# Attention probabilities scaled by their reciprocal sums within the transposition, as products with a diagonal matrix

## The diff under test

GpSimd no longer scales the probabilities. VectorE makes, for each unit, a 128x128 diagonal matrix of the reciprocals (the identity times the column of reciprocals), in one of four buffers, after a wait for its own reciprocal. TensorE's transpositions become products of the unscaled block, as weights, with that diagonal, so that what comes out is transposed and scaled at once. The wait of the transpositions is for the diagonal.

```diff
+            dg = sb("diag_r", [128, 4, 128], F32, st)
+            r_ok = sem("r_ok", st)
-            s_mm, sm_ok, p_exp, rr_ok, pn_ok = [...]
+            s_mm, sm_ok, p_exp, rr_ok = [...]
                 def turn(dst, u, b):
-                    return pe.transpose(dst, pb[:, u % U % 4, 128 * b:128 * b + 128], ident[:, :])
+                    return pe.matmul(dst, pb[:, u % U % 4, 128 * b:128 * b + 128], dg[:, u % 4, :], start=True, stop=True)
                 def turn_local(i, u):
-                    pe.wait_ge(pn_ok, unit_at(i, u + 1))
+                    pe.wait_ge(rr_ok, unit_at(i, u + 1))
...
-                        pe.wait_ge(pn_ok, unit_at(i, 2 * g + half + 1))
+                        pe.wait_ge(rr_ok, unit_at(i, 2 * g + half + 1))
...
-                def norm(i, u):
-                    p = pb[:, u % U % 4, 0:width(u)]
-                    pool.wait_ge(rr_ok, unit_at(i, u + 1))
-                    pool.sem_inc(turn, 1)
-                    pool.tensor_scalar(p, p, stat[:, u % 4, 2:3], 1.0, ALU.mult, ALU.mult).then_inc(pn_ok, 1)
...
                 def recip(i, u):
                     q = stat[:, u % 4, :]
                     dve.wait_ge(p_exp, unit_at(i, u + 1))
-                    dve.reciprocal(q[:, 2:3], q[:, 1:2]).then_inc(rr_ok, 1)
+                    dve.reciprocal(q[:, 2:3], q[:, 1:2]).then_inc(r_ok, 1)
+                    dve.wait_ge(r_ok, unit_at(i, u + 1))
+                    dve.tensor_scalar(dg[:, u % 4, :], ident[:, :], q[:, 2:3], 1.0, ALU.mult, ALU.mult).then_inc(rr_ok, 1)
```

More of the change, by code:

```diff
@@ L1927, in hyena_natten_step @@
             v_in = [sem(f"v_in{n}", st) for n in range(8)]
+            r_ok = sem("r_ok", st)
             m_in, mk_ok, bm_ok, turn, turn_v = [sem(n, st) for n in ("m_in", "mk_ok", "bm_ok", "turn", "turn_v")]
-            s_mm, sm_ok, p_exp, rr_ok, pn_ok = [sem(n, st) for n in ("s_mm", "sm_ok", "p_exp", "rr_ok", "pn_ok")]
+            s_mm, sm_ok, p_exp, rr_ok = [sem(n, st) for n in ("s_mm", "sm_ok", "p_exp", "rr_ok")]
             tl_mm, tc_mm, hl_ok, hc_ok, ll_ok, lc_ok, pv_mm, oh_ok, ol_ok = [
@@ L2222, in prologue @@
                         bias_mask(0, u)
-                    norm(0, 0)
                     bias_mask(0, 3)
-                    norm(0, 1)
                 def step(i, g, last):
@@ L2230, in step @@
                             bias_mask(i, 2 * g + 4 + half)
-                        if scored(g, last):
-                            norm(i, 2 * g + 2 + half)
                 run(pool, prologue, step)
```

## The computation

```python
s_loc = einsum('bhrjqd,bhrjkd->bhrjqk', qb, kg) + bias
s_loc = where(valid, s_loc, -inf)
s_ctx = einsum('bhrjqd,bhkd->bhrjqk', qb, k_ctx)
p = softmax(concatenate([s_loc, s_ctx], axis=-1), axis=-1)
o = einsum(..., p[..., :nk], vg) + einsum(..., p[..., nk:], v_ctx)
```

## Where the time went without the edit

| | |
|---|---|
| time, median of 3 runs | 3832.96 us (3830.51 to 3836.11) |
| the profiled execution | 3835.01 us, span 3833.2 us |
| granted TensorE clock, mean of the span | 0.974 of full |
| attention stage in the trace | about 2358 to 2722 us |
| busy over the span: PE, DVE, ACT, POOL | 94%, 40%, 27%, 32% |

### Profiler output for the unedited kernel

The page is one execution under the profiler, slowest core; times in us unless marked ns, Lnnn a source line. Parts: engine busy times, 40 slices in busy tenths (PEclk is TensorE's granted clock), DMA queues, the critical chain, the costliest instruction groups (busy, mean ns, idle before and its releaser), DMA issues. The chain is left out here.

```text
span 3833.2 us, 47327 instructions
## 1 busy us (share of the span) xinstructions
PE 3599.0 (94%) x19244; PEld 3066.8 (80%) x19244; DVE 1515.4 (40%) x2472; ACT 1034.0 (27%) x1552; POOL 1229.6 (32%) x815
## 2 busy tenths in 40 slices
PE   8999998889999999999979996999899999999997
PEld 7788887667788888888858876888778888888886
DVE  2765553454434443344440013777331122211116
ACT  1441211132511111111242213777434111111113
POOL 1531113533522222222351212666253222222223
PEclk9999999899999999999989998999999999999998
DMA  3253324754122222222243436777211111111111
GB/s 117 94 171 111 106 88 159 241 170 149 45 66 67 81 68 72 66 66 66 72 146 134 150 124 177 172 180 178 88 34 33 39 39 39 39 34 39 39 39 61
DMA packets 178567, 369.58 MB, mean 96 GB/s; under 512 B 17048, under 2 KB 102552, under 8 KB 176697
## 3 DMA queue, kind: packets, MB, share of 16 engines
q1 hardware_dynamic: 172920, 356.21, 29.2%
q10 hardware_dynamic: 5440, 10.49, 0.9%
HBM read 286.93 MB, written 79.69 MB: 96 GB/s over the span
## 5 line engine op out<-in xcount | busy, mean ns | idle before, releaser
L147 POOL TENSOR_TENSOR w_lo<-w_raw,w_hi 128x1024 fp32r<-128x1024 f32 x210 | 505.6, 2408 | 1513.7 <-ACT w_hi L141 1513.7
L155 PE MATMUL ps_r<-a_hi,w_hi 128*128 128x512 f32 (+1 forms) x2112 | 539.3, 358 | 13.0 <-POOL a_lo L1440 10.6
L155 PE MATMUL ps_r<-a_hi,w_lo 128*128 128x512 f32 (+1 forms) x2112 | 535.8, 357 | 0.0
L155 PE MATMUL ps_r<-a_lo,w_hi 128*128 128x512 f32 (+1 forms) x2112 | 535.6, 357 | 0.0
L141 ACT ACTIVATE w_hi<-w_raw 128x1024 fp32r<-128x1024 f32 (+1 forms) x217 | 225.2, 1038 | 1024.9 <-PE ps_r L155 442.3
L155 PEld LDWEIGHTS ps_r<-a_hi,w_hi 128*128 128x128 f32 x2112 | 350.9, 188 | 84.0 <-POOL a_lo L1440 18.2
L155 PEld LDWEIGHTS ps_r<-a_hi,w_lo 128*128 128x128 f32 x2112 | 350.8, 188 | 62.5
L155 PEld LDWEIGHTS ps_r<-a_lo,w_hi 128*128 128x128 f32 x2112 | 350.9, 188 | 62.4 <-issue 1.0
L1632 DVE TENSOR_TENSOR hid_l<-hid_l,ps_r 128x1280 f32<-128x1280 f32 x44 | 65.5, 1488 | 843.0 <-PE ps_r L155 843.0
L1652 DVE SCALAR_TENSOR_TENSOR x_t_l<-ps_r,mod,x_t_l 128x1024 f32<-128x1024 f32 (+1 forms) x288 | 241.4, 880 | 266.0 <-PE ps_r L155 266.0
L1480 POOL TENSOR_TENSOR hid_lo_l<-hid_l,hid_hi_l 128x1280 fp32r<-128x1280 f32 x42 | 134.6, 3205 | 490.7 <-ACT hid_hi_l L1382 490.7
(11 more groups left out here) (232 smaller groups left out, 6517.7 us busy)
## 6 DMA issues: line engine op xcount, KB each, us to landing
w_raw<-in_w_all SPq DMA_DIRECT2D x213, 512.0 KB, 3.6
ada_w_l<-in_ada_t SPq DMA_DIRECT2D x59, 512.0 KB, 3.6
q_hl<-q_d SPq DMA_DIRECT2D x64, 320.0 KB, 5.9
v_hl<-v_d SPq DMA_DIRECT2D x128, 128.0 KB, 2.9
t_tail_f<-in_ada_t SPq DMA_DIRECT2D x24, 512.0 KB, 4.1
k_hl<-k_d SPq DMA_DIRECT2D x32, 384.0 KB, 8.8
spec<-gout_f SPq DMA_DIRECT2D x80, 128.0 KB, 2.1
g_spec_c<-spec ACTq DMA_DIRECT2D x20, 512.0 KB, 5.3
```

Of the source, the lines that this page charges most:

```text
L147: pool.tensor_tensor(wl[:, s, 0:width], raw[:, s, 0:width], wh[:, s, 0:width].bitcast(F32), ALU.subtract).then_inc(w_split, 1)
L155: last = pe.matmul(out[:, c0:c1], w[:, c % 2, blk * 128:blk * 128 + 128], x[:, c0:c1], start=start and b == 0 and term == 0, stop=stop and ...
```

## Timing with the edit

Change in run time: +1.2%.

The kernel became slower: 3882.06 us (median of 4, 3879.67 to 3885.68) against 3834.53 us for the kernel before in the same comparison, a ratio of 1.0122 with a 95% interval of 1.0107 to 1.0137. The forecast was 3898 us, range 3868 to 3925, slower.

What follows compares the result with a forecast made beforehand. TensorE was taken to set the attention stage's pace (busy 45.75 of 50 us). Products add 84 us, waits give back 18 us: +66 us, the stage growing from about 364 to 430 us; predicted 3898 us, range 3868 to 3925.

Steps and rivals of the forecast that it cites:

- the cost: Attention stage, TensorE: a plain f32 product takes 0.23 us, 0.12 us more than a transposition; 704 times, 84 us.
- the gain: Attention stage, TensorE: 18 us counted from the 21.6 + 0.8 us of waits that GpSimd's link ended.
- The price: TensorE's plain f32 product: two records, 0.225 us each at 256 columns in the layer norm; half, 0.115 us, at 128.
- The reason given for the gain: Link ahead of TensorE's transpositions: about 0.8 us of GpSimd's scaling replaced by a VectorE operation of some 0.2 us.
- The diagonal: New VectorE operation per unit, some 0.2 us; 160 take some 35 us with their wait, under TensorE's longer stage.
- The strongest way to the other side: TensorE's diagonal product streams in one record at 0.11 us, only waits go: about 3813 us; faster by over 0.2%: chance 0.04.

## Afterwards

### Why the prediction came out: the right direction, the cost right, the gain wrong in size and in reason

The kernel became 48 us slower because TensorE, which sets the pace of the attention stage, got some 82 us of work more, and only 38 us of this fell into pauses that it had before.

**The main cause: the plain f32 product costs TensorE twice what a transposition does, on the engine that sets the pace.** The forecast put 84 us on 704 products in place of 704 transpositions, 0.12 us more each. Issuing every product twice made the stage 154.0 us longer (0.219 us each), adding the old transposition made it 71.5 us longer (0.102 us each); the difference is 82.5 us, or 87.3 us by the median times of the two runs. This step was right: 384 and 320 transpositions, one record each, became 768 and 640 records.

Part of the hit was luck. The price came from another plain f32 product of the kernel, which shows as two records with a weight load each, 0.225 us apart at 256 columns; half of that, rounded up, was taken for 128 columns (unrounded, 0.1125 us a record, it makes 81 us), and 0.111 us was found. But the columns do not set the time of so short a record. In the kernel before, at full granted clock, the layer norm's sums are plain f32 products of 2 columns each (line 1164), and they are 0.11 us a record as well. Two records of a split product with 512 columns stand above them (start us, us):

```profile
971.21 0.40 PE L1188 MATMUL ps_r<-a_hi,w_hi 128*128 128x512 f32 x1
971.45 0.39 PE L1188 MATMUL ps_r<-a_lo,w_hi 128*128 128x512 f32 x1
...
1011.43 0.97 PEld L1164 LDWEIGHTS ps_x<-meanw,sum_xx_l 128*128 128x128 f32 x8
...
1012.33 0.30 PEld L1166 LDWEIGHTS ps_x<-sum_x_l,meanw 128*128 128x128 f32 x2
```

Eight records take 0.90 us (1011.43 to 1012.33), 0.11 us each. Halving would have gone wrong below 128 columns.

The Trainium skill, "FP8 and Floating Point Precision", section "TensorE Precision Notes", says that true FP32 takes four passes through the array. At 256 columns the trace agrees: a plain product is two records, and each takes 0.225 us, about as long as one record of a split product with 512 columns (0.24 us, the first two lines above). At 128 columns, where 2 columns take as long, no run here shows the passes.

**The gain was mis-sized: 18 us forecast, 38 us found.** The forecast took the waits that TensorE's rows name on GpSimd, 21.6 + 0.8 us, as nearly all that could be won. But the modelled duration of a matmul (273 ns at a spacing of some 110) covers short pauses, and other waits in the stage were left out. Weight loads show it better: before, they were missing for 41.9 us of the stage, after it for 3.5 us. With that the sum closes: 82.5 - 38.4 = 44.1 us, where the stage grew by 43.0 us. With its own 18 us the forecast's sum was +66 us for a measured +48 us: the direction was safe because the cost is more than twice the gain, and the time stayed in the range because the range was wide enough for a gain twice as large.

**The reason given for the gain was wrong.** The forecast won it from a shorter link: 0.8 us of GpSimd's scaling out, 0.2 us of VectorE in. With the products alone, and GpSimd's scaling left as it was, the kernel took 3889 us against 3838 us, as slow as with the whole change, and TensorE's waits for GpSimd fell from 22 us to 1.4 us all the same; weight loads were missing for 408.5 - 402.7 = 5.8 us of the stage there, where it had been 41.9. The pauses went because TensorE's own order of work got longer than the chain of a unit. The new link did not shorten anything by itself: with the old transposition and VectorE's diagonal in place of GpSimd's scaling (the probabilities stay unscaled) the kernel took 3845.6 us against 3838.4 us, a ratio of 1.0014 (0.9998 to 1.0029). Once the products are there, having VectorE's diagonal in place of GpSimd's scaling is worth nothing that these runs can tell from zero (ratios of 1.0122 with it and 1.0135 without it to the kernel before).

**The diagonal was underrated: 0.2 us forecast, 0.55 us on the mean.** With their wait the 160 operations were put at 35 us, and they took 87.5 us: 0.29 us each, but 0.95 us where GpSimd's operation on mask and bias was running. It was rightly called harmless to the changed kernel, where TensorE has the longer stage (VectorE is busy for 44.2 of 50 us, TensorE for 49.98). But it is what makes the new link worthless: with the old transposition, GpSimd's scaling left out and no diagonal built, the kernel took 3814.7 us against 3835.6 us, 21 us faster (with the probabilities unscaled). Whether the diagonal costs this through VectorE's time or through TensorE's longer wait for it was not separated.

**The strongest way to the other side did not come.** It was the product streaming in one record at the transposition's pace, and 3813 us. The rows show two records for each product, as they did for the plain product elsewhere in the kernel before.

Of the 38 us of pauses, some 30 us lay ahead of the transpositions (weight loads waited 29.3 + 1.1 us before and 0.7 us after) and 9 us ahead of the products with the values (12.1 us before, 3.1 us after). They do not simply add up. With the link shortened for nothing, no diagonal and no product, the 30 us went, but the 12.1 us became 23.0 us, and the stage got 20.6 us shorter. So a shorter link could win about 21 us, near the 18 us forecast; the other pauses went only because TensorE's order got longer. What stays open is why the pauses ahead of the products with the values grow when the link gets shorter; TensorE's rows name VectorE's low part of the output, which has to be read before its place is free again, for 7.6 us of them before and for 13.1 us in that run.

### What to carry to other kernels

A transposition by a plain f32 product is not a transposition: before putting a scaling into it, count the records of a plain f32 product in the same trace and price the swap by the spacing of the weight loads, here 0.22 us for 0.10 us. When work is added to the engine that sets the pace, its own pauses are the first thing to be filled, so take them off the price, and read them from PEld, whose gaps the modelled ends of matmuls don't cover. And ask of a shortened link whether the engine that took the work over has the time: here the new work on VectorE made the stage 27 us longer and ate a link worth 21 us. And do not scale a price with the columns down to short products: here a record with its own weight load took 0.11 us at 2 columns as at 128.

### What the hardware showed that was not expected

A diagonal has two durations. Of 141 in the timeline of the kernel after, between 2362 and 2720 us, the 84 that start while GpSimd is idle take 0.29 us, and the 57 that start within an operation of GpSimd on mask and bias take 0.95 us, ending with it or just after it. Timeline of the kernel after:

```profile
2506.14 0.90 POOL L2209 TENSOR_TENSOR bias_m<-mask,rpb_t 128x384 f32<-128x384 bf16 x1 [0.58 <-DVE stat L2240]
...
2506.17 0.95 DVE L2249 TENSOR_SCALAR diag_r<-ident,stat 128x128 f32<-128x128 f32 x1
...
2508.29 0.29 DVE L2249 TENSOR_SCALAR diag_r<-ident,stat 128x128 f32<-128x128 f32 x1
```

GpSimd's operation ends at 2507.04 us, the diagonal beside it at 2507.12 us. With that operation cut from 384 to 64 elements (0.90 to 0.30 us) the longer kind took 0.35 us. VectorE's scaling of an f32 tile in SBUF waits for the whole operation of GpSimd. The Trainium skill, "SBUF — State Buffer", section "Who interferes with whom", says the same: `tensor_scalar` can take the port pair that VectorE and GpSimd share, the pair is an exclusive lock, and the loser blocks fully. The trace agrees: 0.95 us for 0.29 us. GpSimd's operation kept its 0.90 us. It had begun first in all of these cases, all but one by 0.03 to 0.04 us, and no operation on mask and bias began within a diagonal, so no run here shows the other order.
